# Even and odd heads in two pairs of PSUM banks, squared norms by ScalarE from token-order transposes

### What is the reference?

```python
qkv = jax.nn.silu(causal_depthwise_conv(qkv_a, conv_qkv)).astype(f32)
q, k, v = [t.reshape(bsz, seq, DN_HEADS, DN_HEAD_DIM) for t in jnp.split(qkv, 3, axis=-1)]
q = l2_norm(q) * (DN_HEAD_DIM ** -0.5)      # x * rsqrt(sum(x * x) + EPS)
k = l2_norm(k)
beta = jax.nn.sigmoid(b_a.astype(f32))
g = -jnp.exp(a_log.astype(f32)) * jax.nn.softplus(a_a.astype(f32) + dt_bias.astype(f32))
o = gated_delta_rule(q, k, v, beta, g)
```

### What does the change do?

Heads of even number use the banks M[0] and M[1], heads of odd number M[2] and M[3], for dnT, dnC, dnS, dnU and dnB. In dnB, GpSimd's squares, the four products with a column of ones and VectorE's copy of their result are gone. TensorE makes six transposes instead of three (both halves of keys, queries and values), and ScalarE squares four of them with a sum along the free axis, beside the copy of the other three pieces. The steps of a head stand 3.1 chunks apart from those of the next, where the steps of a head took 4.1 chunks for the first head of a group and 3.8 for the others, and dnB of a head stands between dnC and dnS of the next. The first group's four d7 alternate between M[2] and M[3] instead of all using M[2].

```diff
--- before.py
+++ after.py
@@ -127,7 +127,7 @@
 
 RAWS, RING, AHEAD = 6, 7, 4
 FIRST = 4
-DN_STEP = 3.5
+DN_STEP = 3.1
 BASE, LEVELS = 4, 3
 INV_STEP = (2.5, 2.2)
 CONV_STEP = (1.15, 1.0, 1.35)
@@ -167,9 +167,9 @@
         h0 = 4 * g
         s = []
         for h in range(h0, h0 + 4):
-            s += [(("dnT", h), .2), (("dnC", h), 1.2), (("dnS", h), .9), (("dnU", h), DN_STEP - (2.1 if h > h0 else 1.7))]
-            s += [(("dnB", h - 1), .1)] if h > h0 else []
-        s += [("wait", 1), (("dnB", h0 + 3), 1), (("dnV", g), 2), (("dnR", g), 2.5)]
+            s += [(("dnT", h), .2), (("dnC", h), .6)] + ([(("dnB", h - 1), .6)] if h > h0 else [("wait", .6)])
+            s += [(("dnS", h), .9), (("dnU", h), DN_STEP - 2.3)]
+        s += [("wait", .6), (("dnB", h0 + 3), 1), (("dnV", g), 2), (("dnR", g), 2.5)]
         s += [(("dnG", h), 1) for h in range(h0, h0 + 4)]
         a, b = 2 * g, 2 * g + 1
         s += [(("inW", g), 0), (("inA", g), 0), (("inB", g), 2), (("inF", g), INV_STEP[0]), (("inC", g), 0), (("inD", g), INV_STEP[1])]
@@ -568,10 +566,12 @@
             if step == "mao":
                 return [2 + i % 2]
             if step == "d7":
-                return [1 if i in (5, 7) else 2]
+                return [2 + i % 2 if i < 4 else 1 if i in (5, 7) else 2]
+            if step in ("dnT", "dnB"):
+                return [0, 1, 2, 3][2 * (i % 2):2 * (i % 2) + 2]
             if step == "d4y":
                 return [1] if i % 7 == BASE else ([1, 2] if i % 7 < 6 else [2])
-            return {"first": [0], "vec": [3], "ba": [0], "bat": [1], "bas": [2], "dnT": [0, 1], "dnB": [2], "dnR": [1], "dnG": [0, 1],
+            return {"first": [0], "vec": [3], "ba": [0], "bat": [1], "bas": [2], "dnR": [1], "dnG": [0, 1],
                     "d4x": [0],
                     "d5a": [0], "d5b": [1], "d5c": [2], "d5d": [0], "d5e": [1], "gT": [3], "zT": [3],
                     "lnm": [3], "lns": [3], "mas": [0], "mat": [1], "sbT": [0], "sbz": [1], "sbo": [2]}.get(step, [])
@@ -669,9 +669,10 @@
 
             return m[:, par, :, :].rearrange("p m n -> p (m n)").rearrange("p (b c r) -> p b c r", c=2, r=1 << l)
 
-        def dn_source(c):
-
-            return (M[0][:, S:2 * S], M[0][:, 0:S], M[1][:, 0:S])[c]
+        def dn_source(h, c):
+
+            m = M[2 * (h % 2):2 * (h % 2) + 2]
+            return (m[0][:, S:2 * S], m[0][:, 0:S], m[1][:, 0:S])[c]
 
         def dn_tile(h, c):
 
@@ -795,13 +796,6 @@
                 gp.wait_ge(s_ms, src + 1)
                 power(rstd[:, src, :], ssq[:, src, :], T, s_rstd)
 
-            def do_dnB(h):
-                gp.wait_ge(s_silu, 2 * h + 2)
-                if h:
-                    gp.wait_ge(s_np, h)
-                k = ykqv[:, h % 4, 0:2, :]
-                nc.gpsimd.tensor_tensor(scr[:, 0:512].rearrange("p (c s) -> p c s", c=2), k, k, ALU.mult).then_inc(s_sq, 1)
-
             def do_inW(g):
                 if g:
                     gp.wait_ge(s_inC, 16)
@@ -981,21 +975,26 @@
                     sc.wait_ge(s_5cp, h - 3)
                 for c in range(3):
                     col = V_CONV + 24 * (CONV - 1) + dn_tile(h, c)
-                    ins = act(ykqv[:, h % 4, c, :], dn_source(c), ACT.Copy, scale=vt[:, col:col + 1])
+                    ins = act(ykqv[:, h % 4, c, :], dn_source(h, c), ACT.Copy, scale=vt[:, col:col + 1])
                 ins.then_inc(s_tap, 1)
 
             def do_dnS(h):
                 sc.wait_ge(s_cv4, 9 * h + 9)
                 y = ykqv[:, h % 4, :, :]
-                act(M[0][:, :].rearrange("p (c s) -> p c s", c=2), y[:, 0:2, :], ACT.Tanh, scale=0.5)
-                act(M[1][:, 0:S], y[:, 2, :], ACT.Tanh, scale=0.5).then_inc(s_th, 1)
+                act(M[2 * (h % 2)][:, :].rearrange("p (c s) -> p c s", c=2), y[:, 0:2, :], ACT.Tanh, scale=0.5)
+                act(M[2 * (h % 2) + 1][:, 0:S], y[:, 2, :], ACT.Tanh, scale=0.5).then_inc(s_th, 1)
 
             def do_dnB(h):
                 sc.wait_ge(s_back, h + 1)
                 if h >= 4:
                     sc.wait_ge(s_owp, h - 3)
                 sc.wait_ge(s_ss, 1)
-                act(tok[:, h % 4, :, :], M[2][:, 0:384].rearrange("p (c n) -> p c n", c=3), ACT.Copy).then_inc(s_tok, 1)
+                m = M[2 * (h % 2):2 * (h % 2) + 2]
+                act(tok[:, h % 4, :, :], m[1][:, 0:384].rearrange("p (c n) -> p c n", c=3), ACT.Copy).then_inc(s_tok, 1)
+                for a in range(4):
+                    v = m[0][:, 128 * a - 128:128 * a] if a else m[1][:, 0:128]
+                    ins = act(scr[:, 128 * a:128 * a + 128], v, ACT.Square, accum_out=nrm[:, h, a:a + 1])
+                ins.then_inc(s_nrm, 1)
 
             def do_dnV(g):
                 sc.wait_ge(s_lnq, 2 * g + 1)
@@ -1289,7 +1288,7 @@
                         col = V_CONV + 24 * (CONV - 1 - r) + dn_tile(h, c)
                         if r > 1:
                             ve.wait_ge(s_cv4, n + 1 - 3)
-                        vec.scalar_tensor_tensor(out=y[:, r:], in0=dn_source(c)[:, 0:S - r], scalar=vt[:, col:col + 1],
+                        vec.scalar_tensor_tensor(out=y[:, r:], in0=dn_source(h, c)[:, 0:S - r], scalar=vt[:, col:col + 1],
                                                  in1=y[:, r:], op0=ALU.mult, op1=ALU.add).then_inc(s_cv4, 1)
                         n += 1
 
@@ -1297,15 +1296,10 @@
                 ve.wait_ge(s_th, h + 1)
                 y = ykqv[:, h % 4, :, :]
 
-                vec.scalar_tensor_tensor(out=y[:, 0:2, :], in0=M[0][:, :].rearrange("p (c s) -> p c s", c=2), scalar=1.0,
+                vec.scalar_tensor_tensor(out=y[:, 0:2, :], in0=M[2 * (h % 2)][:, :].rearrange("p (c s) -> p c s", c=2), scalar=1.0,
                                          in1=y[:, 0:2, :], op0=ALU.add, op1=ALU.mult).then_inc(s_silu, 1)
-                vec.scalar_tensor_tensor(out=y[:, 2, :], in0=M[1][:, 0:S], scalar=1.0, in1=y[:, 2, :],
+                vec.scalar_tensor_tensor(out=y[:, 2, :], in0=M[2 * (h % 2) + 1][:, 0:S], scalar=1.0, in1=y[:, 2, :],
                                          op0=ALU.add, op1=ALU.mult).then_inc(s_silu, 1)
-
-            def do_dnB(h):
-                ve.wait_ge(s_np, h + 1)
-                ve.wait_ge(s_tok, h + 1)
-                vec.tensor_copy(nrm[:, h, :], M[2][:, 384:388]).then_inc(s_nrm, 1)
 
             def do_dnV(g):
                 hs = slice(4 * g, 4 * g + 4)
@@ -1654,20 +1648,20 @@
                 for c, slot in enumerate((PSLOT[J_Q[g]], PSLOT[J_K[g]], PSLOT[J_V[g]])):
                     for t in range(T):
                         o = 256 * (c % 2) + 128 * t
-                        ins = turn(M[c // 2][:, o:o + 128], proj[:, slot, t, 128 * (h % 4):128 * (h % 4) + 128])
+                        ins = turn(M[2 * (h % 2) + c // 2][:, o:o + 128], proj[:, slot, t, 128 * (h % 4):128 * (h % 4) + 128])
                 ins.then_inc(s_dnT, 1)
 
             def do_dnB(h):
                 pe.wait_ge(s_silu, 2 * h + 2)
                 take("dnB", h)
-                pe.wait_ge(s_sq, h + 1)
-                for a in range(4):
-                    ins = mm(M[2][:, 384 + a:385 + a], scr[:, 128 * a:128 * a + 128], ones[:, 0:1], start=True, stop=True)
-                ins.then_inc(s_np, 1)
+                m = M[2 * (h % 2):2 * (h % 2) + 2]
                 y = ykqv[:, h % 4, :, :]
-                turn(M[2][:, 0:128], y[:, 0, 0:128])
-                turn(M[2][:, 128:256], y[:, 2, 0:128])
-                turn(M[2][:, 256:384], y[:, 2, 128:256]).then_inc(s_back, 1)
+                turn(m[1][:, 0:128], y[:, 0, 0:128])
+                turn(m[1][:, 128:256], y[:, 2, 0:128])
+                turn(m[1][:, 256:384], y[:, 2, 128:256])
+                turn(m[0][:, 0:128], y[:, 0, 128:256])
+                turn(m[0][:, 128:256], y[:, 1, 0:128])
+                turn(m[0][:, 256:384], y[:, 1, 128:256]).then_inc(s_back, 1)
 
             def do_dnR(g):
                 pe.wait_ge(s_ei, g + 1)
```

More of the change, by code:

```diff
@@ L450, in prog @@
         s_silu = sem("dn_silu")
-        s_sq = sem("dn_squares")
         s_back = sem("dn_kv_transposed_back")
         s_tok = sem("dn_kv_by_token")
-        s_np = sem("dn_norms_summed")
-        s_nrm = sem("dn_norms_copied")
+        s_nrm = sem("dn_norms_summed")
         s_lnq = sem("dn_log_norms")
@@ L866, in do_sbn @@
                                             ALU.mult).then_inc(s_sbn, 1)
-            steps = {"rstd": do_rstd, "dnB": do_dnB, "dnG": do_dnG, "inW": do_inW, "d4x": do_d4x, "lnc": do_lnc, "d6": do_d6, "sbk": do_sbk, "sbn": do_sbn,
+            steps = {"rstd": do_rstd, "dnG": do_dnG, "inW": do_inW, "d4x": do_d4x, "lnc": do_lnc, "d6": do_d6, "sbk": do_sbk, "sbn": do_sbn,
                      "mqs": lambda i: mq_power(i, order[i]), "mks": lambda i: mq_power(4 + i, order[4 + i])}
@@ L1563, in _ @@
                      "za": do_za, "dnC": do_dnC,
-                     "dnU": do_dnU, "dnB": do_dnB, "dnV": do_dnV, "dnR": do_dnR, "dnG": do_dnG, "inF": do_inF, "inT": do_inT,
```

(1 more changed line is left out.)

### What does the profiler show before the change?

The page is one execution under the profiler, slowest core; times in us unless marked ns, Lnnn a source line. Parts: engine busy times, 40 slices in busy tenths (PEclk is TensorE's granted clock), DMA queues, the critical chain, the costliest instruction groups (busy, mean ns, idle before and its releaser), DMA issues.

```text
span 1388.7 us, 17340 instructions
## 1 busy us (share of the span) xinstructions
PE 1360.9 (98%) x6459; PEld 1130.3 (81%) x6459; DVE 885.6 (64%) x1327; ACT 752.8 (54%) x1163; POOL 110.5 (8%) x112
## 2 busy tenths in 40 slices
PE   6999998999989999999999999999999999999998
PEld 5888877888878887888888888888888888888887
DVE  4547698787787898774566544564655645556563
ACT  4545543455524565666444555755756757665341
POOL 1001201010300100000000120020020110000000
PEclk9999999999999999999999999999999999999999
DMA  8565445555554575465365655464564564653652
GB/s 268 194 200 167 154 130 161 150 165 158 146 175 136 186 270 188 130 218 176 123 192 164 212 172 181 140 201 163 177 201 141 177 187 149 191 174 121 195 185 76
DMA packets 134205, 239.27 MB, mean 172 GB/s; under 512 B 13888, under 2 KB 19433, under 8 KB 134121
## 3 DMA queue, kind: packets, MB, share of 16 engines
q1 hardware_dynamic: 131945, 233.96, 53.1%
q10 hardware_dynamic: 2176, 4.19, 0.9%
HBM read 234.32 MB, written 3.80 MB: 171 GB/s over the span
## 4 chain that ended last, share of the span: by engine, by line
PE 93%; DVE 3%; issue 1%; SPq 1%; ACT 1%; DMA 0%; DVEq 0%; ACTq 0%
PE job L1581 27%; PE job L1583 27%; PE job L1582 27%; PE mixer L1601 4%; DVE wlo L1218 1%; PE mixer L1810 1%; PE mixer L1830 1%; PE mixer L1702 1%; DVE reg L1292 1%; PE mixer L1848 1%; PE mixer L1716 0%; PE mixer L1861 0%; PE mixer L1714 0%; DMA raw<-in_ev_w_in_dram 0%; SPq L708 0%
## 5 line engine op out<-in xcount | busy, mean ns | idle before, releaser
L1581 PE MATMUL job<-whi,xhi 128*128 128x512 f32 x1728 | 695.2, 402 | 0.0
L1218 DVE TENSOR_TENSOR wlo<-raw,whi 128x1024 fp32r<-128x1024 f32 x432 | 529.4, 1243 | 239.3 <-ACT whi L890 236.6
L1583 PE MATMUL job<-whi,xlo 128*128 128x512 f32 x1728 | 676.8, 392 | 0.0
L1582 PE MATMUL job<-wlo,xhi 128*128 128x512 f32 x1728 | 675.5, 391 | 0.0
L890 ACT ACTIVATE whi<-raw 128x1024 fp32r<-128x1024 f32 x432 | 445.4, 1056 | 142.3 <-PE job L1583 133.6
L1583 PEld LDWEIGHTS job<-whi,xlo 128*128 128x128 f32 x1728 | 325.7, 189 | 70.9
L1582 PEld LDWEIGHTS job<-wlo,xhi 128*128 128x128 f32 x1728 | 326.9, 189 | 63.2
L1581 PEld LDWEIGHTS job<-whi,xhi 128*128 128x128 f32 x1728 | 326.4, 189 | 63.3 <-issue 0.4
L1442 DVE SCALAR_TENSOR_TENSOR cvr<-cvr,vt 128x255 f32<-128x255 f32 (+14 forms) x240 | 103.5, 491 | 0.0
L917 ACT ACTIVATE proj<-job,rstd 128x512 f32<-128x512 f32 x80 | 50.5, 686 | 50.4 <-PE job L1583 43.9
L1234 DVE TENSOR_TENSOR hid<-hid,job 128x512 f32<-128x512 f32 x48 | 30.8, 683 | 50.6 <-PE job L1583 50.6
(11 more groups left out here) (257 smaller groups left out, 882.9 us busy)
## 6 DMA issues: line engine op xcount, KB each, us to landing
raw<-in_od_w_in_dram SPq DMA_DIRECT2D x160, 512.0 KB, 4.5
raw<-in_ev_w_in_dram SPq DMA_DIRECT2D x144, 512.0 KB, 4.0
raw<-in_ev_w_out_dram SPq DMA_DIRECT2D x48, 512.0 KB, 4.6
raw<-in_od_w_out_dram SPq DMA_DIRECT2D x48, 512.0 KB, 4.7
raw<-in_w_mem_kv_dram SPq DMA_DIRECT2D x32, 512.0 KB, 4.3
hid<-in_x_dram SPq DMA_DIRECT2D x4, 512.0 KB, 7.9
reg<-in_mem_dram ACTq DMA_DIRECT2D x4, 512.0 KB, 6.2
hid<-in_x_dram ACTq DMA_DIRECT2D x4, 512.0 KB, 7.7
```

The lines of the kernel that those rows point to most:

```text
L1218: vec.tensor_tensor(wlo[:, c % RING, :, :], raw[:, c % RAWS, :, :], whi[:, c % RING, :, :].bitcast(F32), ALU.subtract).then_inc(s_lo, 1)
L1581: mm(out_, xh, hi, start=first, stop=False)
L1582: mm(out_, xh, lo, start=False, stop=False)
L1583: return mm(out_, xl, hi, start=False, stop=last)
```

### How long did it take before?

| | before |
|---|---|
| time, median of 3 runs | 1391.09 us (1390.8 to 1392.14) |
| the profiled execution: its time | 1390.43 us |
| the profiled execution: its span | 1388.7 us |
| mean granted TensorE clock | 0.993 of full speed |
| TensorE busy | 1360.9 us, 98% of the span |
| VectorE busy | 885.6 us, 64% |
| ScalarE busy | 752.8 us, 54% |
| GpSimd busy | 110.5 us, 8% |
| DMA, mean | 172 GB/s |
| chain of waits that ended last | TensorE 93%, VectorE 3% |

### What happened to the run time?

New time over old: 1.0041, so close to no change.

The changed kernel takes 1396.8 us (median of 5 runs, 1394.78 to 1397.11), the kernel before 1390.8 us in the same comparison. The ratio is 1.0041 with a 95% interval of 1.0027 to 1.0055: about 6 us slower. I had forecast 1390.5 us, between 1387.0 and 1393.8.

A forecast was written before the change was run, and what follows sets the result against it. TensorE, busy for 98% of the span, was taken as the bound: 1391.1 - 3.7 (work) - 0.9 (SiLU wait) + 5 (d7 stalls) = 1391.5, taken as 1390.5 us as stalls may be shorter; eight times in ten 1387.0 to 1393.8.

The forecast's parts named there:

- The change takes 3.7 us of work from TensorE: In dnB, products with ones go (-0.80 us) and three transposes come (+0.34): about -0.46 us a head, -3.7 for eight.
- A wait of 0.9 us for the SiLU: TensorE's wait for the SiLU of the last head may go, -0.9 us, but dnB can wait as long.
- The first group's d7: Four output transposes fall among dnT, dnU and dnB of head 5, sharing M[2] and M[3]: together about 5 us of stalls.
- the second: d7 right before dnT of head 5: TensorE waits about 1 us for ScalarE's copy of 0.47 us.
- the third: d7 two chunks after dnT of head 5 must wait for that head's SiLU: a stall of about 3 us.
- the fourth: d7 right before dnB of head 5: TensorE waits about 1 us for ScalarE's copy of 0.47 us.
- The strongest way to slower: VectorE, about 85% busy: each dnB waits 0.5 us or more, d7 stalls reach 6, 1394.5 us; slower by over 0.2%: 0.18.
- the sum itself: Whole-kernel total of work saved, SiLU wait and d7 stalls: 1391.1 - 3.7 - 0.9 + 5 = 1391.5 us, taken as 1390.5.

### Why was the prediction wrong?

The forecast was 1390.5 us, no difference; the kernel took 1396.8 us, 0.41% more. **The main cause is the shorter spacing of the heads, 3.1 chunks in place of 3.8: it moved the steps behind the heads 3 to 7 chunks forward, onto the gated linear unit of the convolution branch, and TensorE waited 5.2 us for the product of that unit where it had waited 0.3.** With only the transposes that follow this product (and the convolution behind them) put one chunk later the kernel took 1387.9 us, 8.8 us less than the change by the ratios to the kernel before. With the heads spread so that a group is as long as before, and the first group's output transposes (d7) put early, it took 1386.0 us, where with short groups and the same early d7 it took 1393.2; in the traces the waits for the gated unit fell from 5.2 to 1.1 us by that.

- *The change takes 3.7 us of work from TensorE.* Right: its busy time fell by 4.0 us, and a dnB (transposes back and norms) took 0.57 us where it had taken 1.09. With the squared norms alone on the kernel before TensorE's busy time fell by 3.4 us, but its waits grew by 3.0 us in the trace, and the time fell by 1.5 us by the medians (1.0 to 3.6 by the interval of the ratio). I booked the whole amount as gain, though an engine that is done sooner may have to wait for the others: at the first product of the gated unit TensorE arrived 2.6 us sooner than before and waited 2.2 us.
- *A wait of 0.9 us for the SiLU may go, or come back at dnB.* Both: the old one went, and 0.3 and 0.25 us stand at two dnB.
- *The first group's d7, two chunks apart, now share banks with head 5 and cost about 5 us: 1 for the second, 3 for the third, 1 for the fourth.* The mechanism was right. The total, 5.9 us measured, was near by luck, as two of the three parts were off: the waits were 3.2, 2.8 and 0 us. The second was mis-sized since I took ScalarE's copy at its own 0.47 us; ahead of it in ScalarE's queue stood a tanh that waited for VectorE's taps, and two splits. The fourth I had placed right before dnB of head 5, but it stands behind it: in the trace that dnB starts at 307.04 us and this d7 at 310.45. With the four d7 put ahead of all that the kernel took 3.6 us less, since 2.5 us of other waits came in.
- *The strongest way to slower is a VectorE so full that each dnB waits 0.5 us or more, 1394.5 us.* That was the wrong rival: dnB waited 0.5 us in all, and VectorE was busy for 79% of the time from 285 to 325 us, where I had put 85%. It was full at another step: from 358.5 to 363.3 us, up to the end of the second product of the gated unit, it had hardly a gap. Nor does the price add up: 1391.5 with 4 us at the eight dnB and 1 more at d7 is 1396.5. That this is near the measured time is luck.
- **The failed step is the sum itself.** It held only steps that the diff edits and put all others at nothing. It read DN_STEP as spacing of the heads and nothing else, though the steps behind the heads (dnV, dnR, dnG and the inverse) are placed by the position that the heads leave, and the convolution's steps for the most part by the arrival of weights. What stood there in place of nothing was 4.9 us more of waiting for the gated unit.

The books: in the traced executions the change is -4.0 us of TensorE's busy time, +4.9 us at the gated unit, +5.0 us at d7 and SiLU (6.5 for 1.5), -2.2 us at the inverse (7.0 for 9.2) and +0.6 us in smaller waits, 4.3 us in all. The clock is no part of these 4.3 us: the changed kernel had 0.72 from 362 to 368 us behind a wait of 3.0 us, the kernel before 0.83 from 395 to 415 us around one of 3.9, and the means over the span are 0.994 and 0.993. About 2 us more lie in executions of the changed kernel at 0.991 that were not traced. By experiment the parts are 8.8 us for the gated unit and 3.6 us for d7, and they add to 12.4; without both the change gains 6.5 us (ratio 0.9952). Why the later transposes give 8.8 us where the waits were 4.9 is settled only in part: the traced spans differ by 6.9 us, of which 0.9 are other waits and about 1 is busy time at the same instructions, and the edit moved the convolution by one chunk as well.

### What carries over to other kernels?

Where a plan places later work by the end of earlier work, a spacing is not a local number: list every step whose position moves, and look for those of other branches that meet on one engine's queue and for a step of the bounding engine that follows a short way behind. When work is taken from the bounding engine, look also for the results that it will now come for too soon. When two users come to share a buffer, price the wait by what stands in the reader's queue ahead of the read, not by the read. And test the side effects apart from the change: here the same change is 6 us slower as made and 6.5 us faster with two positions moved.

### What did the runs show of the hardware?

The Trainium skill ("SBUF — State Buffer", section on the two sides of SBUF) describes a port pair that VectorE, with two SBUF inputs, and GpSimd hold in turn for whole instructions; the numbers agree with it. At 358.74 us in the kernel before the product took 1.22 us beside GpSimd's additions, and there it was the two additions that took long, 4.81 us where they took 2.53 in the changed kernel (spans of GpSimd are rough). The 1.1 us are part of the second wait for the gated unit, by the durations; no run took them away alone.
- A square of 128 x 128 with a sum takes ScalarE 0.27 to 0.32 us and its separate read of the sum another 0.20 to 0.26 us, overlapped to 0.25 us for the pair.
- Six transposes of 128 x 128 in fp32 took TensorE 0.57 us, where eight passes of products with one column took 0.80 us: one column is not cheap here. The trace shows eight weight loads of 128 x 128 beside the eight passes.
